# Q-projection matmuls issued two per attention item, and the last transposes of a head moved into the next head

### What does this kernel compute?

```python
def diff_attn_rows(q1, q2, k1, k2, v, qpos, kpos, key_real, slopes, lam):
    scale = HEAD_DIM ** -0.5
    dist = jnp.abs(qpos[:, None] - kpos[None, :]).astype(jnp.float32) * key_real[None, :]
    bias = -slopes[:, None, None] * dist[None]
    s1 = jnp.einsum('bqhd,bkhd->bhqk', q1, k1).astype(jnp.float32) * scale + bias
    s2 = jnp.einsum('bqhd,bkhd->bhqk', q2, k2).astype(jnp.float32) * scale + bias
    attn = jax.nn.softmax(s1, axis=-1) - lam * jax.nn.softmax(s2, axis=-1)
    return jnp.einsum('bhqk,bkhe->bqhe', attn.astype(v.dtype), v)
...
    y = rms_norm(y, subln_g) * (1.0 - lambda_init)
```

### What does the change do?

The jobs of a Q projection (eight matmuls and a cast) go into a queue, and two are taken out behind the QK of every item; what is left is issued before the next tile's first QK. The first tile of a head is still projected at once. The pending transposes of a head's last tile are no longer issued at the head's end but behind the K projection of the next head (behind the loop for the last head).

```diff
--- before.py
+++ after.py
@@ -433,6 +433,20 @@
 
     load_wh(0)
     load_wh(1)
+    pending_fin = []
+    fill_q = []
+
+    def flush_fin():
+        while fill_q:
+            fill_q.pop(0)()
+        while pending_fin:
+            T, hh = pending_fin.pop(0)
+            for qb in range(4):
+                P.op("pe", lambda e, qb=qb: e.transpose(out=bankb(7)[:, qb * 128:(qb + 1) * 128], in_=ybf4[:, qb, :], identity=ident[:, :]),
+                     reads=["ybf4", "ident"], writes=[PK(7)])
+            P.op("dve", lambda e, T=T, hh=hh: e.tensor_copy(out=Zy[:, hh, 512 * T:512 * T + 512], in_=bankb(7)[:, 0:512]),
+                 writes=[PK(7)] + [("Zy", hh, 4 * T + qb) for qb in range(4)])
+
     fin_cnt = [0]
     pt_cnt = [0]
     st_cnt = [0]
@@ -455,6 +469,7 @@
             else:
                 P.op("dve", lambda e, pb=pb, n=n, c0=c0: e.tensor_copy(out=KT[:, c0:c0 + n], in_=bank(pb)[:, 0:n]),
                      writes=[PK(pb), ("KT", t)])
+        flush_fin()
         for c in range(8):
             P.op("pe", lambda e, c=c, hs=hs: e.matmul(bank(4)[:16, 0:128], lhsT=Zhn[:, c, 0:16], rhs=Wh[hs][:, c, 256:384],
                                                       start=(c == 0), stop=(c == 7)),
@@ -482,14 +497,27 @@
                     writes=[PK(pb), ("V", 1 + q4)])
         all_kt = [("KT", t) for t in range(9)]
         all_v = [("V", i) for i in range(9)] + ["Vones"]
-        def emit_qproj(T):
+        def emit_qproj(T, immediate=False):
             qs = T % 2
             qcol0 = 16 + 512 * T
+            jobs = []
             for c in range(8):
-                P.op("pe", lambda e, c=c, hs=hs, qcol0=qcol0: e.matmul(
+                jobs.append(lambda c=c, hs=hs, qcol0=qcol0: P.op("pe", lambda e: e.matmul(
                     bank(7)[:, :], lhsT=Wh[hs][:, c, 0:128], rhs=Zhn[:, c, qcol0:qcol0 + 512], start=(c == 0), stop=(c == 7)),
-                    reads=[("Wh", hs, 0)] + all_zhn, writes=[PK(7)])
-            P.op("dve", lambda e, qs=qs: e.tensor_copy(out=QT[qs][:, :], in_=bank(7)[:, :]), writes=[PK(7), ("QT", qs)])
+                    reads=[("Wh", hs, 0)] + all_zhn, writes=[PK(7)]))
+            jobs.append(lambda qs=qs: P.op("dve", lambda e: e.tensor_copy(out=QT[qs][:, :], in_=bank(7)[:, :]),
+                                           writes=[PK(7), ("QT", qs)]))
+            if immediate:
+                for j in jobs:
+                    j()
+            else:
+                fill_q.extend(jobs)
+
+        def drain_fill(n=None):
+            k = 0
+            while fill_q and (n is None or k < n):
+                fill_q.pop(0)()
+                k += 1
 
         THR = 60.0
         slope = SLOPE_A[h]
@@ -629,27 +657,19 @@
             P.op("dve", lambda e: e.tensor_tensor(
                 out=ybf4[:, :, :], in0=yv4[:, :, :], in1=subln[:, :].unsqueeze(1).broadcast_to([128, 4, 128]), op=ALU.mult),
                 reads=["yv4", "subln"], writes=["ybf4"])
-            pending_fin.append(T)
+            pending_fin.append((T, h))
             issue_scratch(2)
 
-        pending_fin = []
-
-        def flush_fin():
-            while pending_fin:
-                T = pending_fin.pop(0)
-                for qb in range(4):
-                    P.op("pe", lambda e, qb=qb: e.transpose(out=bankb(7)[:, qb * 128:(qb + 1) * 128], in_=ybf4[:, qb, :], identity=ident[:, :]),
-                         reads=["ybf4", "ident"], writes=[PK(7)])
-                P.op("dve", lambda e, T=T, h=h: e.tensor_copy(out=Zy[:, h, 512 * T:512 * T + 512], in_=bankb(7)[:, 0:512]),
-                     writes=[PK(7)] + [("Zy", h, 4 * T + qb) for qb in range(4)])
-
-        emit_qproj(0)
+        emit_qproj(0, immediate=True)
         prev = None
         since_fin = 0
         for it in items:
+            if it["first_in_tile"]:
+                drain_fill()
             emit_qk_exp(it)
             if it["first_in_tile"] and it["T"] + 1 < 8:
                 emit_qproj(it["T"] + 1)
+            drain_fill(2)
             if prev is not None:
                 emit_pv_post(prev)
             prev = it
@@ -659,9 +679,10 @@
                     flush_fin()
                     since_fin = 0
         emit_pv_post(prev)
-        flush_fin()
+        drain_fill()
         if h + 2 < 4:
             load_wh(h + 2)
+    flush_fin()
     issue_scratch(100)
     A.release(m2)
     if stage <= 2:
```

### What did one profiled run look like?

One profiled execution on the slowest core, in us unless ns is written; L12 is line 12 of the kernel. 1 busy time (PEld: TensorE's weight loads), 2 busy tenths in 40 slices (PEclk: granted clock), 3 DMA queues, 4 the chain that ended last, 5 costly groups with the idle time before them and its releaser, 6 DMA issues.

```text
span 3520.1 us, 49919 instructions; the slowest of 8 cores (3491.8 to 3520.1 us)
## 1 busy us (share of the span) xinstructions
PE 2707.1 (77%) x17900; PEld 1372.3 (39%) x17900; DVE 1230.4 (35%) x2332; ACT 1244.7 (35%) x1421; POOL 245.4 (7%) x268
## 2 busy tenths in 40 slices
PE   1265677687776777757776599969899898998988
PEld 1143334354443544434333244424444343443433
DVE  3346444523323223234666122221323213232132
ACT  2223256557775576751444122211102011020111
POOL 1100100100000000010000133310000000000000
PEclk9986788798898988978776799989999999999999
DMA  4413311210000000002000400033444344343443
GB/s 113 113 21 40 51 25 26 52 11 7 1 1 6 1 1 1 1 21 17 1 1 1 72 1 1 1 96 131 153 143 160 126 156 156 139 160 120 161 157 131
DMA packets 95423, 226.75 MB, mean 64 GB/s; under 512 B 28864, under 2 KB 52672, under 8 KB 83792
## 3 DMA queue, kind: packets, MB, share of 16 engines
q1 hardware_dynamic: 43296, 193.15, 16.0%
q0 software_dynamic: 51888, 30.41, 6.6%
HBM read 237.17 MB, written 34.08 MB: 77 GB/s over the span
## 4 chain that ended last, share of the span: by engine, by line
PE 58%; DVE 13%; ACT 11%; issue 9%; DMA 6%; POOL 2%; DVEq 1%; ACTq 0%; SPq 0%; POOLq 0%
PE psf L1018 18%; PE psf L882 9%; PE psf L562 8%; ACT Pt L547 7%; PE psf L1045 6%; PE psf L521 4%; DMA Wd<-scr_d 3%; ACT Pt L536 2%; PE psf L448 2%; DVE tmpf L532 2%; PE psf L489 2%; PE psf L735 2%; PE psf L469 2%; ACT Ptb L790 1%; DVE tmpb L786 1%
## 5 line engine op out<-in xcount | busy, mean ns | idle before, releaser
L562 PE MATMUL psf<-Vaug,Pt 128*128 128x129 bf16 (+1 forms) x5920 | 554.7, 242 | 348.7 <-ACT Pt L536 107.8
L547 ACT ACTIVATE Pt<-psf,cst 128x1024 bf16<-128x1024 f32 x580 | 625.9, 1112 | 177.1 <-PE psf L521 174.4
L1018 PE MATMUL psf<-hn1T,Wgu 128*128 128x512 bf16 x2816 | 628.1, 387 | 11.8 <-DVE hn1T L970 11.8
L562 PEld LDWEIGHTS psf<-Vaug,Pt 128*128 128x128 bf16 (+1 forms) x5920 | 401.9, 106 | 599.9 <-issue 590.6
L1018 PEld LDWEIGHTS psf<-hn1T,Wgu 128*128 128x128 bf16 x2816 | 279.8, 100 | 358.3 <-issue 39.1
L1045 PE MATMUL psf<-Wd,hidT 128*128 128x512 bf16 x1408 | 312.5, 379 | 24.9 <-DMA Wd<-scr_d 24.0
L521 PE MATMUL psf<-QT,KT 64*128 64x512 bf16 (+1 forms) x1480 | 325.5, 436 | 3.8 <-DVE QT L492 3.8
L1023 ACT ACTIVATE sgf<-psf 128x512 f32<-128x512 f32 x176 | 105.1, 597 | 513.5 <-PE psf L1018 513.5
L1025 DVE TENSOR_TENSOR hidT<-psf,sgf 128x512 bf16<-128x512 f32 x176 | 121.7, 692 | 450.0 <-PE psf L1018 383.3
L363 ACT ACTIVATE junk<-h 128x1024 bf16<-128x1024 f32 x64 | 67.4, 1053 | 500.8 <-DVE h L952 460.0
L536 ACT ACTIVATE Pt<-tmpf 128x1024 bf16<-128x1024 f32 x128 | 135.2, 1057 | 237.1 <-DVE tmpf L532 177.9
(11 more groups left out here) (113 smaller groups left out, 2549.1 us busy)
## 6 DMA issues: line engine op xcount, KB each, us to landing
Wgu<-scr_gu SPq DMA_DIRECT2D x88, 1024.0 KB, 6.3
Wd<-scr_d SPq DMA_DIRECT2D x88, 512.0 KB, 3.6
xt<-x SPq DMA_DIRECT2D x32, 512.0 KB, 3.6
xin<-x SPq DMA_DIRECT2D x32, 512.0 KB, 4.0
out<-outt SPq DMA_DIRECT2D x32, 512.0 KB, 2.9
scr_gu<-w_ff_gate POOLq DMA_DIRECT2D x11, 512.0 KB, 5.8
scr_gu<-w_ff_up POOLq DMA_DIRECT2D x11, 512.0 KB, 7.7
scr_d<-w_ff_down POOLq DMA_DIRECT2D x11, 512.0 KB, 6.2
```

The lines of the kernel that those rows point to most:

```text
L547: P.op("act", lambda e, pbi=pbi, stin=stin, col=col: e.activation(out=Pt[pbi][:, :, :], in_=stin, func=AF.Exp, scale=0.125, bias=cst[:, co ...
L562: P.op("pe", lambda e, s=s, qb=qb, ob=ob, oo=oo, ri=ri, pbi=pbi, rows=rows, kb=kb, bi=bi, nb=nb: e.matmul(PS3[:, ob, oo:oo + 129], lhsT=Pt ...
L1018: P.op("pe", lambda e, c=c, sl=sl, tsel=tsel, fi=fi, bg=bg: e.matmul(bank(bg + tsel)[:, :], lhsT=Wgu[sl][:, c, tsel, fi * 128:(fi + 1) * 1 ...
```

### How fast was the old version?

| | |
|---|---|
| time, median of 3 runs (lowest to highest) | 3732.38 us (3548.57 to 3781.06) |
| profiled execution, its own time | 3521.6 us |
| its span on the slowest core | 3520.1 us |
| PE busy | 2707.1 us, 77% |
| ACT busy | 1244.7 us, 35% |
| DVE busy | 1230.4 us, 35% |
| differential attention, roughly | 190 to 1575 us of the span |
| granted PE clock, mean of the core | 0.887 |

### Faster or slower?

The edit saved 2.5% of the run time.

The changed kernel takes 3441.00 us (median of 10 runs) against 3523.89 us (10 runs), 83 us less. The ratio is 0.9754, 95% interval 0.9731 to 0.9777, which by itself makes it 87 us.

The account below looks back on a forecast made before the run. PE and ACT were taken to alternate as the limit in the differential attention. Boundaries (36 us) and head ends (27.0 us, some 3 back) made 60 us, taken as 55, from base 3535: 3480 us, range 3430 to 3540.

Parts of the forecast that it names:

- PE and ACT alternate as the limit: In the differential attention PE and ACT take turns as limit; ACT needs about 1.07 us per item, PE waits briefly.
- The spread gains 1.3 us at each of 28 boundaries, 36 us: At tile starts, four heads with seven each, the 1.90 us projection burst leaves the path before the PV; 36 us gained.
- two of the four pairs of projection matmuls come back on the path: At items where PE has no slack, two of four spread pairs, about 0.48 us each, cost time again.
- the waits that were to take up the pairs: The other pairs fall into PE's wait for acc or waits for Pt, 91.9 us in 226 cases, 0.41 us each.
- The first head gains little, since it waits on DVE chains: 5 us off: In the first head the spread barely touches the DVE chains, so the 60 us sum was taken as 55.
- 27 us at three head ends, 3 us of them back: At three head ends PE no longer idles for ybf, 27.0 us; some 3 us return through DVE's K casts.
- The feared stall of the K projection behind DVE's chain: After a head's end DVE finishes its chain before casting K tiles; PE has only four banks ahead; some 3 us lost.
- A lower clock could eat the gain: Lower clock and delayed QK grow waits for Pt and acc by half, 119 us; about 3600 us; slower by over 2%: 0.06.
- The base, 3535 us: Whole kernel before the change: midway between the profiled execution, 3521.6 us, and the lowest timed run, 3548.57 us.
- within 2%: Whole kernel: time changes by at most 2%, chance 0.61; faster by over 2% had 0.33, slower 0.06.

### Why was the prediction right in direction and too small in size?

The main cause of the measured gain is order: two things whose results were not needed yet stood ahead of things that the next work needed. At a tile boundary the next tile's eight projection matmuls (the burst) and their cast stood ahead of the old tile's last PV, the matmuls with V, and of the evacuation of its accumulators; at a head's end four transposes that wait some 9 us for DVE's chain stood ahead of the next head's K projection. The kernel went from 3523.89 to 3441.00 us (ratio 0.9754). With the projection issued in one piece again and only the transposes deferred the kernel kept 30 us of the gain (ratio 0.9916); with the transposes back at the head's end and only the projection spread it kept 57 us (ratio 0.9839). That the matmuls are spread matters little: in one piece, but behind the old tile's last PV, the burst gave tiles 1 to 6 of all heads the same 918 us as the spread (962 us before). Spreading as such is worth some 9 us, in each head's tile 0, where there is no old tile.

Point by point:

- *PE and ACT alternate as the limit, and a tile boundary is a chain of burst, PV, evacuation, PV.* Right. At a boundary the first two items took 5.57 us before and 3.87 us after. With the burst in one piece behind the PV they took 3.83 us, the 1.89 us of matmuls lying over the 2.19 us of evacuation.
- *The spread gains 1.3 us at each of 28 boundaries, 36 us.* This is the term that was mis-sized: it measured 53 us. The 24 boundaries that have an old tile to finish (the starts of tiles 1 to 6) gave 44 us, 1.8 us each; tile 0, which has none, gave 9 us over four heads, 2.2 us each. Two steps were off. The first: the prediction saw the burst in front of the PV, but not the DVE cast behind it, which held the evacuation back by another 0.4 us. The evacuation began 0.88 us after the PV started, and 0.45 us after the change; at the kernel before's own boundary without a projection, ahead of tile 7, it was 0.44 us. The second: the prediction let two of the four pairs of projection matmuls come back on the path, about 0.95 us. The two pairs in a tile's first two items cost 0.3 us together (3.87 us, and 3.57 us where the pairs begin only at the third item), and the other two next to nothing: the three items behind took 5.87 us before and 5.89 us after. As for the waits that were to take up the pairs, those for the exponentials hardly changed (91.9 us before, 90.2 after). The one for the evacuation fell from 41.2 to 16.5 us; with no pair in it, it was 29.8 us, so that the earlier evacuation and the pair have about half of the fall each.
- *The first head gains little, since it waits on DVE chains: 5 us off.* Wrong. It gained 11 us from its first to its last QK (190.2 to 179.0), about what the second did (242.4 to 230.7). Its boundaries run through the same evacuation as the others: their first two items fell by 1.7 us, as in every head.
- *27 us at three head ends, 3 us of them back.* Slightly small: the way from a head's last QK to the next head's first fell from 47.7 to 37.8 us, three times, 30 us. The K projection now starts right behind the last PV; the transposes still run, for 0.38 us behind the K projection where they took 0.58 us in front of it. The feared stall of the K projection behind DVE's chain did not come: the changed kernel's trace has no wait of PE for a cast of K.
- *A lower clock could eat the gain.* It did not, and little of the gain can come from a higher one. The granted clock over the third head was 0.88 before, 0.90 in the changed kernel and 0.88 with the burst behind the PV (means of eight cores), and in that run tiles 1 to 6 were as quick as with the spread. The Trainium skill's rule that activity releases the throttle (TensorE: Matmul & The Clock Gate, section "Part 1: The HAM clock gate") is not tested by any run here. A share of a few us for the clock in the changed kernel is not excluded; it was not measured by itself.
- *The base, 3535 us.* It was 11 us too high: 3523.89 us were measured. Of the 39 us between the forecast 3480 us and the measured 3441.00 us, 28 are the gain's and 11 the base's, both to the same side; the range was wide enough for them together.
- *Odds.* The sum of the terms stopped at 60 us, cut to 55, so "within 2%" looked likeliest; with the two terms as measured, 53 and 30 us, it is 83 us, 2.4%.

What stays open: the 0.4 us of the cast are read from timelines, since no run moved the cast alone. And little is left to gain from the projection at a boundary: the first two items take 3.54 us where nothing is projected, against 3.87 us in the changed kernel, 0.3 us at each of 24 boundaries. What PE still waits there, 0.18 and 0.41 us in the last head's tile 6, was gone with the burst behind the PV, and the two items took as long.

### What carries over to other kernels?

Where two accumulation groups meet, put independent matmuls behind the last matmul of the old group, not ahead of it: there they run while the accumulators are evacuated, here 1.89 us of matmuls under 2.19 us of evacuation; spread over the items they did as well here. Look also at the queue of the engine that evacuates: a copy that waits for those matmuls must not stand in front of the evacuation. To price such a thing beforehand, look for a place in the same trace that lacks it: here the last tile of a head, which projects nothing, takes 3.54 us for its first two items, and the others took 5.57. And at the end of a loop move what waits for a long elementwise chain (here four transposes behind 9 us) past the next independent block of matmuls; the two kinds of gain, 30 and 57 us, simply added up.

### What was not expected of the hardware?

ACT, which in mid-tile is close to the limit (two exponentials take 2.12 us), starved 1.88 us in one go when the burst stood behind the PV, without loss against the spread, whose starvation at the same boundary is 0.20, 1.33 and 0.20 us (tiles 1 to 6 took 918.5 and 918.0 us). At this boundary, then, ACT's idle time did not set the pace, and how it was cut did not matter; that the evacuation set it is a reading of these rows, not a test.
